# Two C tiles of a state space mixer, projected for the latent tokens only

### Which function is being tuned?

```python
z_l, xbc_l, dt_l, ... = split(u_l @ w_in)          # latent tokens
z_c, xbc_c, dt_c, ... = split(u_c @ w_in)          # context tokens
xbc_l = silu(conv_latent(xbc_l, conv_ssd_w) + conv_ssd_b)
xbc_c = silu(centred_dwconv(xbc_c, conv_ssd_w) + conv_ssd_b)
xs, bm, cm = split(xbc)                            # x, B and C of the scan

def ssd_scan(xs, dt, a_neg, bm, cm, h0):           # once over context, then over latent
    cb = einsum(cm, bm)                            # C enters y_diag and y_off only
    y_diag = einsum(cb * lmat, xdt)
    states = einsum(bm, xdt * decay_end)
    h_last, h_prev = lax.scan(step, h0, (states, chunk_decay))
    y_off = einsum(cm, h_prev) * exp(acum)
    return y_diag + y_off, h_last

_, h_ctx = ssd_scan(context ...)                   # DEPTH is 1: only h_ctx of it is used
yl, _ = ssd_scan(latent ..., h_ctx)
```

### Which lines change?

The width of the tiles of kind C becomes 512 (LAT) in place of 768 (TOK). `width` decides in `products` whether the context columns are multiplied, and in `evacuate` and `taps` whether they are evacuated and convolved. `target` is cut to that width, and with it the SiLU.

```diff
     def width(t):
-        return LAT if W_TILES[t][0] in ("q", "z") else TOK
+        return LAT if W_TILES[t][0] in ("q", "z", "C") else TOK
...
             kind, n = W_TILES[t]
             if kind in ("B", "C"):
-                return bcT[:, "BC".index(kind), :]
+                return bcT[:, "BC".index(kind), 0:width(t)]
```

### What did one profiled run look like?

The page is one execution under the profiler, slowest core; times in us unless marked ns, Lnnn a source line. Parts: engine busy times, 40 slices in busy tenths (PEclk is TensorE's granted clock), DMA queues, the critical chain, the costliest instruction groups (busy, mean ns, idle before and its releaser), DMA issues.

```text
span 3404.2 us, 52504 instructions
## 1 busy us (share of the span) xinstructions
PE 3266.5 (96%) x21470; PEld 2671.2 (78%) x21470; DVE 1687.9 (50%) x2820; ACT 1488.1 (44%) x2424; POOL 296.4 (9%) x311
## 2 busy tenths in 40 slices
PE   8999999999988989898899999999999999999999
PEld 5778888888877878786677777887877877788787
DVE  4655665666534656556554444334344444533432
ACT  4362442344346575333565554223246655532211
POOL 0000320130003423001000000000000000000010
PEclk9999999999999999899999999999999999999999
DMA  9922434434730102423322223234422222233242
GB/s 360 368 74 82 123 89 142 131 99 146 232 107 22 46 27 84 142 95 122 93 84 80 80 86 103 95 97 139 140 90 75 80 86 80 81 106 98 87 151 85
DMA packets 141519, 383.29 MB, mean 113 GB/s; under 512 B 15296, under 2 KB 23616, under 8 KB 141280
## 3 DMA queue, kind: packets, MB, share of 16 engines
q1 hardware_dynamic: 132880, 349.91, 31.6%
q0 software_dynamic: 8400, 30.02, 2.7%
HBM read 350.31 MB, written 29.56 MB: 112 GB/s over the span
## 4 chain that ended last, share of the span: by engine, by line
PE 55%; DVE 2%; ACT 1%; issue 1%; DVEq 0%; DMA 0%; POOL 0%; ACTq 0%
PE lay_acc L2592 42%; PE lay_acc L2629 3%; PE lay_sA L2709 1%; PE lay_sB L2629 1%; PE lay_sA L2629 1%; PE lay_ob L2727 1%; PE lay_tb L2688 1%; PE lay_om L2592 1%; PE lay_om L2737 0%; DVEq L3081 0%; PE lay_om L2609 0%; PE lay_nb L2670 0%; PE lay_sA L2609 0%; DVE all_x_sb L3082 0%; PE lay_sB L2609 0%
## 5 line engine op out<-in xcount | busy, mean ns | idle before, releaser
L2592 PE MATMUL lay_acc<-lay_u_hi,lay_whi 128*128 128x512 f32 x2144 | 852.4, 398 | 9.2 <-ACT lay_sq_hi L2835 9.2
L2592 PE MATMUL lay_acc<-lay_u_hi,lay_wlo 128*128 128x512 f32 x2144 | 838.9, 391 | 0.0
L2592 PE MATMUL lay_acc<-lay_u_lo,lay_whi 128*128 128x512 f32 x2144 | 837.9, 391 | 0.0
L3025 DVE TENSOR_TENSOR lay_wlo<-all_x_sb,lay_whi 128x1024 fp32r<-128x1024 f32 x320 | 399.9, 1251 | 481.5 <-ACT lay_whi L2809 480.7
L2809 ACT ACTIVATE lay_whi<-all_x_sb 128x1024 fp32r<-128x1024 f32 x320 | 337.2, 1056 | 580.4 <-PE lay_acc L2592 407.1
L2592 PEld LDWEIGHTS lay_acc<-lay_u_hi,lay_whi 128*128 128x128 f32 x2144 | 404.8, 189 | 106.4 <-ACT lay_sq_hi L2835 10.0
L2592 PEld LDWEIGHTS lay_acc<-lay_u_hi,lay_wlo 128*128 128x128 f32 x2144 | 404.5, 189 | 86.6
L2592 PEld LDWEIGHTS lay_acc<-lay_u_lo,lay_whi 128*128 128x128 f32 x2144 | 405.4, 189 | 81.7
L924 PE MATMUL proj_lat<-proj_u_hi,proj_whi 128*128 128x512 f32 x816 | 333.3, 408 | 1.1 <-DVE proj_wlo L1176 1.1
L924 PE MATMUL proj_lat<-proj_u_hi,proj_wlo 128*128 128x512 f32 x816 | 320.4, 393 | 0.0
L924 PE MATMUL proj_lat<-proj_u_lo,proj_whi 128*128 128x512 f32 x816 | 320.3, 392 | 0.0
(11 more groups left out here) (510 smaller groups left out, 5292.6 us busy)
## 6 DMA issues: line engine op xcount, KB each, us to landing
all_x_sb<-units_dram SPq DMA_DIRECT2D x288, 512.0 KB, 3.5
tokens_unit_stage<-in_units_dram SPq DMA_DIRECT2D x212, 256.0 KB, 2.7
front_stage<-in_w_ada_dram SPq DMA_DIRECT2D x64, 512.0 KB, 7.7
front_stage<-in_w_kv_dram SPq DMA_DIRECT2D x32, 512.0 KB, 6.3
tokens_kv_out<-in_w_ada_dram SPq DMA_DIRECT2D x64, 256.0 KB, 3.3
all_x_sb<-out_units_dram SPq DMA_DIRECT2D x32, 512.0 KB, 3.5
all_x_sb<-scr_arow SPq DMA_DIRECT2D x32, 256.0 KB, 4.6
all_x_sb<-in_xT_dram SPq DMA_DIRECT2D x4, 1536.0 KB, 10.1
```

What stands on the lines that cost most here:

```text
L2592: mm = pe.matmul(bank_of(t)[:], w[:, i % SLOTS, k, :], u[:, kt, :], start=(kt == n == 0), stop=(kt == KT - 1 and n == 2))
L3025: dve.tensor_tensor(wlo[:, g % SLOTS, :, :], stage[:, g % DEEP, :, :], whi[:, g % SLOTS, :, :].bitcast(F32), ALU.subtract)\
```

### How long did it take before?

| | before |
|---|---|
| time, median of 3 runs | 3409.47 us |
| span of the profiled execution | 3404.2 us |
| TensorE busy (PE) | 3266.5 us, 96% |
| weight load busy (PEld) | 2671.2 us, 78% |
| VectorE busy (DVE) | 1687.9 us, 50% |
| ScalarE busy (ACT) | 1488.1 us, 44% |
| GpSimd busy (POOL) | 296.4 us, 9% |
| projection, 512 latent columns | 816 products for each of three kinds, mean 392 to 408 ns |
| projection, 256 context columns (all but the tile on the banks s1 and s2) | 432 for each of three kinds, mean 280 ns |

### What was expected?

The prediction took TensorE to bound the kernel where the change acts. It summed 11.0 - 1.5 - 0.5 = 9.0 us saved, giving 3400.5 us, range 3398 to 3404.

### What happened to the run time?

New time over old: 0.994, so faster.

The changed kernel takes 3389.17 us (median of 5 runs, 3387.12 to 3394.29), the kernel before, timed with it, 3409.47 us: the ratio is 0.994, with a 95% interval of 0.9928 to 0.9952. That is 20 us less where 9 were forecast. The span of the profiled execution went from 3404.2 to 3387.4 us, 16.8 us less; the runs of one kernel lie up to 14 us apart here, and the profiled execution of before was one of its shorter ones.

A forecast was written before the change was run, and what follows sets the result against it.

The forecast's parts named there:

- The products' price: C tiles of the projection: 0.11 us per context product by distance between starts, about 5.5 us a tile.
- 11.0 forecast: Both C tiles: TensorE time saved by removing the context products, before losses, 11 us.
- What is lost: Projection: 1.5 us turned into wait before the eighth block of u, and 0.5 us around the second C tile.
- one term of it: Second C tile, shorter neighbouring units while the scan's last two heads run: nothing much beyond 0.5 us lost.
- the scan's waits around the second C tile: The diagonal product waits 1.3 us on VectorE twice in all, one of these in 500 to 520 us.
- The two of 1.3 us: Diagonal product's waits on VectorE; the way to slower had them grow to over 17 us together, chance of slower 0.04.
- the sum: Whole kernel: 11.0 - 1.5 - 0.5 = 9.0 us gained, to 3400.5 us.

The follow-up runs named there:

- the stage moved by 192 instructions: The changed kernel with 96 small products of 64x64 by 64 columns added eight units before the projection's end: 3405.25 us (0.9988).

### Why the direction was right, and the size wrong

The forecast was 9.0 us, all in the projection; 20 were measured. In the profiled executions, which lie 16.8 us apart, the projection gave 8.3, and the delta rule stage behind it, which the change doesn't touch, 7.3.

**The products' price was right.** The forecast took 0.115 us for one context product of 256 columns, from the distance between starts and not from its busy time of 0.28 us. After the change the latent products follow each other at 0.23 us where a pair took 0.34. The 8.3 us that the projection gained and the 3.7 us by which TensorE's waits in it grew make 12.0 us, for 11.0 forecast. Priced by busy time, the 96 products would have been 27 us.

**What is lost was seen, and one term of it was too small.** The forecast said that 1.5 us saved ahead of the eighth block of u, the projection's input, would turn into a wait, because ScalarE, which makes u, is busy without a gap there: the wait grew by 1.6 us, and ScalarE is busy 15.00 of 15 us in both traces. It allowed 0.5 us more for all else, and named the scan's waits around the second C tile. The two of 1.3 us became one of 2.1, but a transposition waits 2.4 us for ScalarE where it had waited 0.2, and with the other waits the loss is 2.1 us. At the first product behind the projection the changed kernel is 8.5 us ahead, 0.2 of which it had already at the projection's start. With the products kept and only ScalarE's and VectorE's share cut, it is 1.6 us ahead, 0.6 of which it had at the projection's start, and the kernel takes 3406.31 us: the gain, the stage's too, comes from taking TensorE's products out.

**The step that failed is the sum.** It added the projection's terms and took the remaining 2,400 us as unchanged, because their work is unchanged. It had noted that the removed products take their weight loads along, and drew nothing more from it. They are also 192 instructions less in TensorE's stream, so all later work stands at another place in it. What the delta rule stage gained by that, 7.3 us, stood in the sum as nothing; it is luck of place, at which nothing in the change aims.

**The main cause of what was not forecast:** the delta rule stage takes 343.0 us and not 350.3, because its instructions moved against the blocks of 16 KB in which TensorE's instructions are loaded (2.80 MB in 171 packets, one for about 250 matmuls and weight loads). In the kernel before, TensorE stands still for 2.3 us some 77 us into that stage, waiting for no engine, 0.4 us after a load of instructions began; the granted clock then falls to 1.2 GHz for the next stretch. Summed over the stage, gaps that nothing in the profile ends are 6.1 us before (3.0 + 1.7 + 0.8 + 0.6) and 2.4 after (0.9 + 0.9 + 0.6), and the profile grants 1.2 GHz for 36 us of the stage before and 27 after; an estimate from the two levels is that at most half of those 9 us is lost time. Both together bound the gain from above: 3.7 + 4.6 = 8.3 us, for 7.3 measured.

That the place does it, without the rest of the change, was shown by adding work. The kernel before with all its context products and 16 small products more, 64 instructions, has its stage at the same place in the blocks as the changed kernel: it takes 3401.33 us, 0.9985 of the kernel before (0.9976 to 0.9994), and its stage 343.3 us. With 128 small products, two whole blocks, the kernel before keeps its gap (2.0 us) and its stage of 351.2 us and takes 3422.49 us; the changed kernel with the same 128 keeps its stage of 340.8 us. Four kernels at the old place have a gap of 2.0 to 2.3 us and a stage of 350 to 356 us; five at the new one have at most 0.9 us, and 341 to 346 us.

The Trainium skill's page "Runtime: NRT & Kernel Launch", in "Instruction fetch mechanics", says that an engine's instructions are refilled in 16 KiB blocks of 256. The runs agree, with 2.80 MB in 171 packets for TensorE, and two packets more for 512 instructions more. The page also calls the crossing of a block "mostly hidden"; that holds for most of the 171, since TensorE has only seven gaps that nothing ends in the whole kernel before, and not for this one, beside which it stood still for 2.3 us and its clock fell.

**What was thought first, and fell:** that the stage gained because it ran at another moment, its waits falling differently on the clock. With a pure wait of about 1.4 and 3.5 us put ahead of it the changed kernel's stage takes 341.1 and 345.7 us, and with 2.1 us the stage of the kernel before takes 350.3. But a part of the clock does go by the moment: behind the 3.5 us the stage has gaps of 1.9 us in all, and yet 38 us at 1.2 GHz, more than the kernel before. So the gaps and the fall behind the big one go with the place; for the other falls, two of which cost the kernel before 1.5 us each (135 and 176 us into the stage), that isn't shown.

**What stays open.** About 3.5 us of the 20 lie between the profiled executions (16.8 us apart) and the medians. The projection may hold most of them: from its first to its last product it takes 824.2 us in the profiled execution of the kernel before, and 826.9 in that of the same kernel with the wait of 2.1 us behind the projection, so the 8.3 us are known to some 3 us only. Why this one load isn't hidden, where others are, was not tried: in the kernel before, data transfers keep the DMA engines at nine tenths or more up to about 1091.4 us, and the load starts at 1090.9, so it may have had to share them. That is argued, not shown; and that TensorE stood still for the load itself is read from the place and from the load's start, since the gap outlasts the packet by 1.6 us. With the stage moved by 192 instructions it had its gap of 2.5 us and yet took only 345.3 us, so one gap isn't the whole of it.

### What carries over to other kernels?

Taking matmuls out moves every later instruction in TensorE's stream. In a stage of very short products that can be worth nearly as much as the matmuls themselves (7.3 us beside 8.3 here), either way; of a 0.6% result nearly half can be luck of place. When a stage that wasn't touched changes its length, look for gaps that no engine ends and compare them with the loads of the instruction queue. To tell place from work, add a handful of products that nobody reads ahead of the stage, and as a control as many as fill whole blocks of instructions. Count what they become in the trace first.

### What was not expected of the hardware?

- Beside a load of its instructions TensorE stood still for 2.0 to 2.5 us in five kernels, and at most 0.9 us in six others whose stage does the same work at another place in the blocks.
- A gap of 2.3 us costs more than 2.3 us: TensorE is then granted 1.2 GHz for the stretch behind it (0.50 from 1094.60 to 1098.00 us). The Trainium skill's page "TensorE: Matmul & The Clock Gate", in its part on oscillation, describes this for gaps left by DMA waits; here no wait for a transfer of data ends the gap, and it begins 0.4 us after a load of instructions.
- One fp32 product of 64x64 by 64 columns is two matmuls with two weight loads in the trace, and took 0.12 us from one to the next (96 in 11.2 us).
